# Hybrid streaming encoder step on 8 cores: score matmuls of the first head pair moved into the last projection, and a new order of the attention's pieces on TensorE

## The chip, the cores and the metric

The kernel runs on all 8 cores of one Trainium2 chip (trn2), each core with its own 128 rows of the prompt and one of 8 running streams. No core waits for another; all share the chip's HBM. The metric is device time in microseconds of the slowest core.

## The reference, cut to what matters

```python
h = rms_norm(x, norm_g[0])
qa, ka, va, fa, xb, yb, qc, kc, vc = jnp.split(h @ w_in, split_points, axis=-1)
logf = log_sigmoid(fa + b_forget)
o_fox  = fox_attention(qa, [hist, ka], [hist, va], [hist, logf])  # causal, score + c_q - c_k, c = cumsum(logf)
o_lru  = rglru_block(xb, yb, ...)                                 # conv, gates, linear scan, gelu gate
o_band = band_attention(qc, [hist, kc], [hist, vc], rel_table)    # 9 chunks of 64, relative bias, mask
x = x + rms_norm([o_fox | o_lru | o_band] @ w_out, norm_g[1])
h2 = rms_norm(x, norm_g[2])
gate, val = jnp.split(h2 @ w_up, 2, axis=-1)
x = x + rms_norm((gelu(causal_dwconv(gate)) * val) @ w_down, norm_g[3])
```

The prompt has 1024 rows of 1024 channels, a stream has 16 new rows over 256 cached ones, and each of the two attentions has 4 heads of 64 channels. All is float32.

## The kernel before, in words

The program is written out by hand, one instruction list for each engine, with semaphores between them; nothing is scheduled by a tool.

A core holds the activations turned (channels on partitions): 1040 columns, of which the last 146 are its own (2 halo rows, 128 prompt rows, 16 stream rows). First come the projections, `OUTS` on TensorE: the matmuls of fv, fk, bk and bv run in three passes over a split of the float32 operands into a high and a low half (`w_hi`, `w_lo`, `h_hi`, `h_lo`). The last of them is bv, the band values: 7 token tiles of 128 rows, in groups of 3, 3 and 1 (`BV_TILES`), 24 matmuls a tile (L1291), one PSUM bank a tile, alternately from bank 0 and bank 3. After each group ScalarE scales it out of PSUM (`take_band_values`, L667), which raises `out_used`.

Then comes the attention, in ten steps (`STEPS`): FX (fox rows of the stream and the halo), fox heads 1 to 4, BX (the same rows for the band), band heads 6 to 9. Heads go in pairs (`PAIRS`). A step is: scores on TensorE (`head_scores` L1403, or `scores` L1441, into PSUM banks 0 to 3; FX in 6 and 7), `take_scores` on VectorE (adds `cum_all` or `band_bias`, L1115, and finds the least), `exponent` on ScalarE (L601), `normalise` on VectorE (L1127, into `probs`), `turn_probs` on TensorE (64-wide transposes into banks 4 and 5, L1459, or L1452 and L1454), `turned_back` on ScalarE (into `probs_t`, L619, or `turned_x`, L611 and L612), `head_values` (L1489, L1494, L1497) or `values_x` (L1473) on TensorE into bank 6, and `take_output` on VectorE (L1137, L1139). Between these pieces TensorE runs `mix_out` (L1544), parts of the product with `w_out` for one 128-channel output tile `d`; the weights of `d` are `direct[d // 2]`.

GpSimd (POOL) has a short list: the causal mask is added to `cum_all` (L468); then, for each fox head s, `halo_columns(s)` (L479) copies the halo columns into `probs_t`, and `band_table` (L485) subtracts the mask from the bias table of the stream rows and of a band head. The list is in this order: halo 1, wait for `bias_loaded` (all four bias and mask loads), table x, table of head 0, halo 2, table of head 1, halo 3, table of head 2, halo 4, table of head 3. `head_values` of heads 1 and 2 waits for `halo_ready` of both.

All loads go out from SyncE in one written order. The bias and mask loads (L428 to L431, 1.96 MB together) wait until `out_done` has counted all of `OUTS`, that is until bv's last matmul is done, because their tiles, `probs` among them, lie over `h_hi` and `h_lo`, which bv reads. Behind them in the queue are `x_own`, `direct` 2 to 4 and the first four tiles of `w_down`. Tiles 2 to 5 of `direct` lie over `w_hi` and `w_lo`.

After the attention the up and down projections run on TensorE (L1630 and L1638) with no gap that a slice of the profile shows.

## Time and profile before

| what | value |
| --- | --- |
| time, three runs | 395.07, 395.35 and 442.29 us, median 395.35 |
| the profiled execution | 395.25 us, slowest core's span 393.5 us (core 7) |
| spans of the eight cores | 387.4 to 393.5 us |
| PE, DVE, ACT, POOL busy | 93%, 52%, 37%, 4% of the span |
| HBM read | 63.88 MB, 166 GB/s over the span |

The span runs from the first to the last instruction of core 7; 1.75 us of the execution's own time lie outside it. Times within the trace count from the span's start. PE is TensorE's matmuls, PEld its weight loads, DVE VectorE, ACT ScalarE, SPq the queue of SyncE, which issues the DMAs. A matmul of float32 counts as two in the profile.

### The profile page before, as it was taken

What the parts mean: (1) busy time and instruction counts of PE and PEld (TensorE: products, weight loads), DVE (VectorE), ACT (ScalarE), POOL (GpSimd) and SP (SyncE); (2) the same over time, 40 slices, a digit from 0 to 9 for tenths busy, and PEclk for the clock granted to TensorE, in tenths of its full rate; (3) what the DMA queues carried; (4) which work ended last, traced back from release to release, by engine and by line L of the source; (5) the groups of instructions that cost most, each with busy time, mean ns of one, the idle gap of its engine ahead of it and who ended that gap; (6) DMA issues with size and microseconds to landing.
All of it is one profiled execution on the core that took longest, in us unless ns stands there. A gap on an engine that the chain in (4) does not pass through costs nothing.

```text
span 393.5 us, 6849 instructions; the slowest of 8 cores (387.4 to 393.5 us)
## 1 busy us (share of the span) xinstructions
PE 365.3 (93%) x2873; PEld 340.8 (87%) x2873; DVE 203.1 (52%) x501; ACT 146.4 (37%) x257; POOL 14.7 (4%) x22
## 2 busy tenths in 40 slices
PE   1999999999999999999668999999999999999991
PEld 1889998998998998598457899899999999999990
DVE  2699777193597294641635337743423423423335
ACT  2595534867934856441624642300000000000032
POOL 0000000000000000001071000000000000000002
PEclk9999999999999999999869999999999999999997
DMA  7992025002200503550999638778888788730001
GB/s 165 306 333 96 11 100 215 2 0 108 107 2 9 188 19 108 215 213 24 301 323 342 221 132 308 291 230 254 267 283 268 246 289 264 245 136 0 2 7 60
DMA packets 14790, 65.82 MB, mean 167 GB/s; under 512 B 1936, under 2 KB 3732, under 8 KB 9768
## 3 DMA queue, kind: packets, MB, share of 16 engines
q1 hardware_dynamic: 14760, 65.38, 49.8%
q8 instruction: 23, 0.38, 0.4%
q14 instruction: 7, 0.06, 0.1%
HBM read 63.88 MB, written 1.50 MB: 166 GB/s over the span
## 4 chain that ended last, share of the span: by engine, by line
PE 86%; ACT 3%; DVE 3%; issue 3%; DMA 3%; SPq 1%; POOL 1%; DVEq 0%; POOLq 0%
PE PS L1630 23%; PE PS L1278 16%; PE PS L1291 12%; PE PS L1638 12%; PE PS L1337 4%; PE PS L1544 4%; PE PS L1521 3%; DMA x_in<-in_x 3%; PE PS L1260 2%; PE PS L1441 2%; PE PS L1489 1%; PE PS L1403 1%; PE PS L1351 1%; PE PS L1459 1%; ACT sq L544 1%
## 5 line engine op out<-in xcount | busy, mean ns | idle before, releaser
L1630 PE MATMUL PS<-x_g,direct 128*128 128x144 f32 (+1 forms) x496 | 63.9, 286 | 0.0
L1630 PEld LDWEIGHTS PS<-x_g,direct 128*128 128x128 f32 x496 | 62.3, 189 | 0.1
L763 ACT ACTIVATE conv<-conv 128x146 f32<-128x146 f32 x24 | 7.9, 327 | 121.4 <-DVE conv L1223 121.4
L1638 PE MATMUL PS<-f,dn 128*128 128x144 f32 x384 | 50.7, 286 | 0.9 <-DVE f L1230 0.9
L1638 PEld LDWEIGHTS PS<-f,dn 128*128 128x128 f32 x384 | 48.5, 190 | 1.1 <-issue 1.1
L1217 DVE TENSOR_TENSOR gate_pad<-PS,inverse 128x130 f32<-128x130 f32 x23 | 6.7, 293 | 71.8 <-PE PS L1630 71.8
L1630 PE MATMUL PS<-x_g,raw 128*128 128x146 f32 (+1 forms) x256 | 32.9, 286 | 0.0
L1630 PEld LDWEIGHTS PS<-x_g,raw 128*128 128x128 f32 x256 | 32.2, 189 | 0.0
L630 ACT ACTIVATE gate_r<-PS,par 64x348 f32<-64x348 f32 x24 | 13.2, 548 | 30.2 <-PE PS L1260 30.0
L1278 PEld LDWEIGHTS PS<-h_lo,w_hi 128*128 128x128 f32 x128 | 20.9, 188 | 1.6 <-issue 1.6
L1278 PE MATMUL PS<-h_lo,w_hi 128*128 128x384 f32 (+1 forms) x128 | 22.3, 328 | 0.0
L1278 PEld LDWEIGHTS PS<-h_hi,w_lo 128*128 128x128 f32 x128 | 20.9, 188 | 1.6 <-issue 1.6
L1278 PE MATMUL PS<-h_hi,w_lo 128*128 128x384 f32 (+1 forms) x128 | 22.2, 328 | 0.0
L1278 PE MATMUL PS<-h_hi,w_hi 128*128 128x384 f32 (+1 forms) x128 | 22.2, 328 | 0.0
L1278 PEld LDWEIGHTS PS<-h_hi,w_hi 128*128 128x128 f32 x128 | 20.9, 188 | 0.0
L1337 PE MATMUL PS<-h_hi,w_hi 128*128 128x384 f32 (+1 forms) x48 | 11.0, 367 | 9.9 <-ACT h_hi L536 9.9
L1291 PE MATMUL PS<-w_hi,h_hi 128*128 128x260 f32 (+1 forms) x128 | 18.4, 286 | 0.0
L1291 PEld LDWEIGHTS PS<-w_hi,h_hi 128*128 128x128 f32 x128 | 16.3, 188 | 2.2 <-issue 2.2
L1337 PEld LDWEIGHTS PS<-h_hi,w_hi 128*128 128x128 f32 x48 | 8.3, 211 | 11.3 <-issue 9.6
L1291 PE MATMUL PS<-w_lo,h_hi 128*128 128x260 f32 (+1 forms) x128 | 17.8, 281 | 0.0
L1291 PE MATMUL PS<-w_hi,h_lo 128*128 128x260 f32 (+1 forms) x128 | 17.8, 281 | 0.0
L1291 PEld LDWEIGHTS PS<-w_lo,h_hi 128*128 128x128 f32 x128 | 16.3, 188 | 0.0
(216 smaller groups left out, 578.7 us busy)
## 6 DMA issues: line engine op xcount, KB each, us to landing
direct<-in_wup SPq DMA_DIRECT2D x16, 1024.0 KB, 6.4
dn<-in_wdn SPq DMA_DIRECT2D x24, 512.0 KB, 5.8
raw<-in_win SPq DMA_DIRECT2D x8, 1024.0 KB, 6.1
raw<-in_wup SPq DMA_DIRECT2D x8, 1024.0 KB, 5.8
raw<-in_wo SPq DMA_DIRECT2D x2, 1024.0 KB, 8.3
cum_all<-cum_dram SPq DMA_DIRECT2D x1, 2048.0 KB, 8.9
direct<-in_wo SPq DMA_DIRECT2D x2, 1024.0 KB, 14.7
x_in<-in_x SPq DMA_DIRECT2D x4, 384.0 KB, 9.1
```

The source lines that it names most:

```text
L630: last = act.activation(dst[rows, cols], PS[src, bank, 0:LC], ACT.Sigmoid, bias=par[rows, bias + j:bias + j + 1])
L763: act.activation(conv[j % 3][:, :], conv[j % 3][:, :], ACT.Gelu_apprx_tanh).then_inc(gelu_ready, 1)
L1217: dve.tensor_tensor(g[:, 0:FH + OWN], gate[:, 0:FH + OWN], inv[1][:, 0:FH + OWN], ALU.mult)
L1260: last = pe.matmul(PS[out, bank, 0:LC], gate_w[lower, gate, j, lower], xconvs[j % 2][lower, LC * c:LC * (c + 1)], start=True, stop=True)
L1278: last = pe.matmul(out, weight(u, wp)[:, k, t * P:(t + 1) * P], halves[ap][:, k, cols], start=(m == 0 and k == 0), stop=(m == 2 and k == K ...
L1291: last = pe.matmul(out, halves[ap][:, k, cols], weight(u, wp)[:, k, 0:width], start=(m == 0 and k == 0), stop=(m == 2 and k == KD - 1))
L1337: last = pe.matmul(PS[:, 3 * t + g, 0:w], weight(0, wp)[:, k, t * P:(t + 1) * P], halves[ap][:, k, c0:c0 + w], start=(m, k) == (0, 0), sto ...
L1441: last = pe.matmul(flat[rows, cols], lhs, rhs, start=start, stop=stop, skip_group_check=True)
L1521: last = pe.matmul(PS[:, b0 + t, 0:N], w[:, k, t * P:(t + 1) * P], h_own[:, k, :], start=k == 0, stop=k == KD - 1)
L1544: last = pe.matmul(mixed_of(d), w[:, k, (d % 2) * P:(d % 2 + 1) * P], mix[:, k, :], start=(d % 3 == 0 or d == KD - 1) and k == BY_LRU[0], ...
L1630: last = pe.matmul(ps[:, side * N:N + side * NY], w[:, side, k, :], x1_g[:, k, cols], start=j > 0 and side == 0 and k == 0, stop=k == KD - ...
L1638: last = pe.matmul(down_of(d), dn[j % DOWN_RING][:, d * P:(d + 1) * P], f[j % 3][:, :], start=j == 0 and d % 3 == 0, stop=j == FT - 1, ski ...
```

## The change

- bv is done in two groups, of 3 and 4 token tiles. The second group's four tiles lie two to a bank in banks 4 and 5 (`BV_PLACES`), so that banks 0 to 3 are free.
- The scores of the first pair (heads 1 and 2) are issued within bv, after the first tile of the second group. They wait for the groups that used banks 0 to 3, not for all.
- The probabilities of that pair go to tiles of their own, `early_probs`, which lie over `w_hi[0]`, that is over `direct[2]`. So `direct[2]` is loaded later: behind the first `w_down` tiles, and after the third turn.
- `cum_all` is loaded and masked in two halves, two heads each; a head waits for its half only.
- VectorE takes the scores of the second pair before the output of FX. ScalarE has `exponent(1)` ahead of the last band values and `exponent(2)` behind them, and turns and exponents alternate.
- TensorE's pieces stand in a new order; the number of each kind is the same.

```diff
@@
-        ("fq", 0), ("bk", 0), ("bk", 1), ("bq", 0), ("bv", 0), ("bv", 1), ("bv", 2)]
+        ("fq", 0), ("bk", 0), ("bk", 1), ("bq", 0), ("bv", 0), ("bv", 1)]
...
-BV_TILES = [(0, 3), (3, 3), (6, 1)]
+BV_TILES = [(0, 3), (3, 4)]
+BV_PLACES = [[(0, 0), (1, 0), (2, 0)], [(4, 0), (4, 1), (5, 0), (5, 1)]]
...
+        with ExitStack() as s:
+            early_probs = [sb(f"early_probs{k}", [P, SEQ], F32, s) for k in range(2)]
...
-            return valid if s == FX else probs[s % 4]
+            return valid if s == FX else early_probs[s - 1] if s in PAIRS[0] else probs[s % 4]
...
                 elif r == 2:
-                    sp.wait_ge(out_done, NO)
+                    sp.wait_ge(probs_turned, 3)
...
-            sp.dma_start(cum_all[:, :, :], i["cum_dram"].partition_broadcast(P)).then_inc(cum_loaded, 16)
+            for k in range(2):
+                sp.dma_start(cum_all[:, 2 * k:2 * k + 2, :], i["cum_dram"][2 * k:2 * k + 2].partition_broadcast(P)).then_inc(cum_loaded[k], 16)
...
-            for r in range(2, RING - 1):
+            for r in (3, 4):
                 load_direct(r)
             for j in range(DOWN_RING // 2):
                 load_down(j)
+            load_direct(2)
...
+            exponent(1)
             take_band_values(1)
-            take_band_values(2)
+            exponent(2)
             turned_back(FX)
-            for pair in PAIRS:
-                if pair[0] == BX + 1:
-                    exponent(BX)
-                    turned_back(BX)
+            turned_back(1)
+            exponent(3)
+            turned_back(2)
+            exponent(4)
+            for s in PAIRS[1]:
+                turned_back(s)
+            exponent(BX)
+            turned_back(BX)
+            for pair in PAIRS[2:]:
...
-                    dve.wait_ge(cum_all_ready, 1)
+                    dve.wait_ge(cum_all_ready, h // 2 + 1)
...
+                elif (kind, j, part) == ("bv", 1, 0):
+                    head_scores(PAIRS[0])
...
                 if pair == PAIRS[0]:
-                    all_evacuated(pe)
+                    for out in (("fk", 1), ("fq", 0), ("bv", 0)):
+                        evacuated(pe, out)
...
-            head_scores(PAIRS[0])
...
+            pe.wait_ge(lru_done, LT)
+            pe.wait_ge(exp_ready, 1)
+            head_scores(PAIRS[1])
+            all_evacuated(pe)
             turn_probs(FX)
+            mix_out(0, BY_LRU)
             values_x(FX)
             turn_probs(1)
-            head_scores(PAIRS[1])
+            mix_out(1, BY_LRU)
             turn_probs(2)
-            pe.wait_ge(lru_done, LT)
-            mix_out(0, BY_LRU)
+            scores(BX)
             head_values(PAIRS[0])
             turn_probs(3)
-            scores(BX)
+            mix_out(2, BY_LRU)
             turn_probs(4)
-            mix_out(1, BY_LRU)
+            head_scores(PAIRS[2])
             head_values(PAIRS[1])
             turn_probs(BX)
-            head_scores(PAIRS[2])
-            mix_out(2, BY_LRU)
             values_x(BX)
```

TensorE at the end of bv, before. L1291 is a matmul of bv (three rows of x8 make a tile), L1403 the scores of heads 1 and 2:

```order
L1291 MATMUL PS<-w_hi,h_hi 128x256 x8
L1291 MATMUL PS<-w_lo,h_hi 128x256 x8
L1291 MATMUL PS<-w_hi,h_lo 128x256 x8
L1291 MATMUL PS<-w_hi,h_hi 128x256 x8
L1291 MATMUL PS<-w_lo,h_hi 128x256 x8
L1291 MATMUL PS<-w_hi,h_lo 128x256 x8
L1403 MATMUL PS<-kt_f,q 128x512 x4
```

The same place now, from the scores on (L1314 is bv, L1427 a pair's scores):

```order
L1427 MATMUL PS<-kt_f,q 128x512 x4
L1314 MATMUL PS<-w_hi,h_hi 128x256 x8
L1314 MATMUL PS<-w_lo,h_hi 128x256 x8
L1314 MATMUL PS<-w_hi,h_lo 128x256 x8
L1314 MATMUL PS<-w_hi,h_hi 128x256 x8
L1314 MATMUL PS<-w_lo,h_hi 128x256 x8
L1314 MATMUL PS<-w_hi,h_lo 128x256 x8
L1314 MATMUL PS<-w_hi,h_hi 128x256 x8
L1314 MATMUL PS<-w_lo,h_hi 128x256 x8
L1314 MATMUL PS<-w_hi,h_lo 128x256 x8
L1427 MATMUL PS<-kt_f,q 128x512 x4
```

The four score matmuls stand three tiles earlier; the first matmuls behind bv are now the scores of heads 3 and 4.

TensorE before, from `head_values` of heads 1 and 2 (L1489, L1497) to that of heads 3 and 4. L1459 is a turn, L1441 the scores of BX, L1544 a `mix_out`:

```order
L1489 MATMUL PS<-probs_t,v_f 64x130 x14
L1497 MATMUL PS<-probs_t,v_f 64x128 x2
L1459 MATMUL PS<-cst,probs 128x64 x16
L1441 MATMUL PS<-cache_k,q_x 64x256
L1441 MATMUL PS<-kt_b,q_x 64x512
L1441 MATMUL PS<-kt_b,q_x 64x128
L1441 MATMUL PS<-kt_b,q_x 64x512
L1441 MATMUL PS<-cache_k,q_x 64x256
L1441 MATMUL PS<-kt_b,q_x 64x128 x3
L1459 MATMUL PS<-cst,probs 128x64 x16
L1544 MATMUL PS<-mix,raw 128x146 x4
L1489 MATMUL PS<-probs_t,v_f 64x130 x14
```

The same stretch now (L1513 and L1521 are `head_values`, L1483 a turn, L1567 a `mix_out`, L1427 the scores of heads 6 and 7):

```order
L1513 MATMUL PS<-probs_t,v_f 64x130 x14
L1521 MATMUL PS<-probs_t,v_f 64x128 x2
L1483 MATMUL PS<-cst,probs 128x64 x16
L1567 MATMUL PS<-mix,raw 128x146 x4
L1483 MATMUL PS<-cst,probs 128x64 x16
L1427 MATMUL PS<-kt_b,q 128x512 x2
L1427 MATMUL PS<-kt_b,q 128x128 x2
L1513 MATMUL PS<-probs_t,v_f 64x130 x14
L1521 MATMUL PS<-probs_t,v_f 64x128 x2
L1476 MATMUL PS<-cst,probs 128x64 x3
L1478 MATMUL PS<-cst,probs 128x8 x5
```

The scores of BX are gone from behind the first `head_values`; a `mix_out` stands there, and the scores of heads 6 and 7 stand ahead of the second one.

TensorE before, from the turn of BX (L1452, L1454) to the turn of head 6; L1473 is `values_x`:

```order
L1452 MATMUL PS<-cst,probs 128x64 x3
L1454 MATMUL PS<-cst,probs 128x8 x5
L1403 MATMUL PS<-kt_b,q 128x512 x2
L1403 MATMUL PS<-kt_b,q 128x128 x2
L1544 MATMUL PS<-mix,raw 128x146 x4
L1473 MATMUL PS<-turned_x,cache_v 64x16 x4
L1473 MATMUL PS<-turned_x,v_b 64x16 x2
L1473 MATMUL PS<-turned_x,cache_v 64x16 x4
L1473 MATMUL PS<-turned_x,v_b 64x16 x2
L1459 MATMUL PS<-cst,probs 128x64 x10
```

The same stretch now (L1476 and L1478 are the turn of BX, L1497 is `values_x`):

```order
L1476 MATMUL PS<-cst,probs 128x64 x3
L1478 MATMUL PS<-cst,probs 128x8 x5
L1497 MATMUL PS<-turned_x,cache_v 64x16 x4
L1497 MATMUL PS<-turned_x,v_b 64x16 x2
L1497 MATMUL PS<-turned_x,cache_v 64x16 x4
L1497 MATMUL PS<-turned_x,v_b 64x16 x2
L1483 MATMUL PS<-cst,probs 128x64 x10
L1427 MATMUL PS<-kt_b,q 128x512 x2
L1427 MATMUL PS<-kt_b,q 128x128 x2
```

Scores and a `mix_out` between the turn of BX and its values are gone.

## Rows read from the trace of the kernel before

**Rows 1.** The page, 40 slices of the span: PE busy and granted clock, tenths.

```profile
PE   1999999999999999999668999999999999999991
...
PEclk9999999999999999999869999999999999999997
```

**Rows 2.** Cores of the profiled execution: span, mean granted clock.

```profile
core 3: 387.4 us, clock 0.991
...
core 7: 393.5 us, clock 0.981
```

**Rows 3.** Chain that ended last, core 7: start us, us, what.

```profile
187.70 8.32 issue
...
197.58 1.99 POOL band_bias L485
...
199.86 3.30 PE PS L1489 x28
...
203.58 1.03 PE PS L1459 x15
204.61 2.31 PE PS L1441 x13
206.91 0.66 PE PS L1459 x16
...
211.41 0.39 PE PS L1452 x3
...
216.14 0.53 PE PS L1459 x10
```

**Rows 4.** Timeline, core 7: start, us, engine, what [idle before, releaser].

```profile
183.67 0.33 SPq L428 DMA_DIRECT2D band_bias<-in_rel  x1
...
184.29 1.99 PE L1403 MATMUL PS<-kt_f,q 64*128 64x512 f32 x8 [0.66 <-ACT v_b L667]
...
196.05 1.53 POOL L485 TENSOR_TENSOR bias_x<-mask_x,bias_x 72x640 f32<-72x640 f32 x1 [8.35 <-DMA mask_x<-in_bmask_x]
...
199.86 3.30 PE L1489 MATMUL PS<-probs_t,v_f 128*64 128x130 f32 x28 [4.21 <-POOL probs_t L479]
```

**Rows 5.** Timeline, core 7: single pieces of the attention.

```profile
172.35 1.21 ACT L667 ACTIVATE v_b<-PS,inv_tok 128x256 f32<-128x256 f32 x3 [10.96 <-PE PS L1291]
...
194.38 1.26 PE L1544 MATMUL PS<-mix,raw 128*128 128x146 f32 x8
...
208.69 1.78 PE L1489 MATMUL PS<-probs_t,v_f 128*64 128x130 f32 x28
...
212.47 0.20 ACT L612 ACTIVATE turned_x<-PS 128x40 f32<-128x40 f32 x1
...
214.38 0.83 ACT L601 ACTIVATE probs<-probs,stat 128x640 f32<-128x640 f32 x1 [1.71 <-DVE stat L1115]
```

**Rows 6.** Timeline, core 7: DVE scales 128x1024, without and beside POOL.

```profile
189.03 0.75 DVE L1127 TENSOR_SCALAR probs<-probs,stat 128x1024 f32<-128x1024 f32 x1
...
198.29 1.98 DVE L1127 TENSOR_SCALAR probs<-probs,stat 128x1024 f32<-128x1024 f32 x1
```

**Rows 7.** Windows, core 7: us, PE, PEld, DVE, ACT, POOL busy (x), PEclk, DMA share, GB/s.

```profile
190.80:194.20 3.40, 3.40 (x22) 1.62 (x20) 0.70 (x3) 0.81 (x1) 0.00 (x0) 0.50 0.96 247
...
197.70:199.80 2.10, 0.00 (x0) 0.00 (x0) 2.06 (x3) 0.08 (x1) 2.10 (x3) 0.50 0.88 304
199.90:204.40 4.50, 4.50 (x48) 4.17 (x48) 0.67 (x2) 0.00 (x0) 2.48 (x3) 0.50 1.01 343
```

**Rows 8.** Timeline, core 3: the bias loads and what follows them.

```profile
182.37 0.33 SPq L428 DMA_DIRECT2D band_bias<-in_rel  x1
...
192.53 1.55 POOL L485 TENSOR_TENSOR bias_x<-mask_x,bias_x 72x640 f32<-72x640 f32 x1 [6.15 <-DMA mask_x<-in_bmask_x]
...
194.05 1.53 POOL L485 TENSOR_TENSOR band_bias<-band_mask,band_bias 128x640 f32<-128x640 f32 x1
...
195.87 0.33 PE L1489 MATMUL PS<-probs_t,v_f 128*64 128x130 f32 x2 [1.47 <-POOL probs_t L479]
```

More of the change, by code:

```diff
@@ L267, in encoder_step @@
         new_scanned = sem("new_scanned")
-        cum_stored, cum_loaded, cum_all_ready = sem("cum_stored"), sem("cum_loaded"), sem("cum_all_ready")
+        cum_stored, cum_loaded, cum_all_ready = sem("cum_stored"), [sem(f"cum_loaded{k}") for k in range(2)], sem("cum_all_ready")
         tables_ready, halo_ready = sem("tables_ready"), sem("halo_ready")
@@ L350, in probs_of, with bv_place @@
         def probs_of(s):
-            return valid if s == FX else probs[s % 4]
+            return valid if s == FX else early_probs[s - 1] if s in PAIRS[0] else probs[s % 4]
+        def bv_place(j, c):
+            bank, half = BV_PLACES[j][c]
+            return PS[:, bank, DH * half:DH * (half + 1)]
         block = ctx.enter_context(nc.Block())
@@ L464, in _ @@
             step = Chain(pool, pool_step)
-            pool.wait_ge(cum_loaded, 16)
-            own = cum_all[:, :, SEQ - OWN:SEQ]
-            pool.tensor_tensor(own, own, cst[:, C_CM:C_CM + P].rearrange("p (a c) -> p a c", a=1).to_broadcast([P, H, P]),
-                               ALU.add).then_inc(cum_all_ready, 1)
+            for k in range(2):
+                pool.wait_ge(cum_loaded[k], 16)
+                own = cum_all[:, 2 * k:2 * k + 2, SEQ - OWN:SEQ]
+                pool.tensor_tensor(own, own, cst[:, C_CM:C_CM + P].rearrange("p (a c) -> p a c", a=1).to_broadcast([P, 2, P]),
+                                   ALU.add).then_inc(cum_all_ready, 1)
             def halo_columns(s):
@@ L666, in take_band_values @@
                     tok = BK0 // P + t if t < 6 else 8
-                    last = act.activation(v_b[:, t, :], PS[:, 3 * (n % 2) + c, 0:DH], ACT.Copy, scale=inv_tok[:, tok:tok + 1])
+                    last = act.activation(v_b[:, t, :], bv_place(j, c), ACT.Copy, scale=inv_tok[:, tok:tok + 1])
                 last.then_inc(out_used[n % 2], 1)
@@ L1148, in _ @@
                     take_output(BX - 1)
-                for s in pair:
-                    take_scores(s)
+                if pair != PAIRS[1]:
+                    for s in pair:
+                        take_scores(s)
                 for s in pair:
                     normalise(s)
+                if pair == PAIRS[0]:
+                    for s in PAIRS[1]:
+                        take_scores(s)
                 take_output(pair[0] - 1)
@@ L1528, in _ @@
                     t0, nt = BV_TILES[j]
-                    tokens(u, DH, [(PS[:, b0 + c, 0:DH], token_tile(BK0 + P * (t0 + c) if t0 + c < 6 else NEW0))
+                    tokens(u, DH, [(bv_place(j, c), token_tile(BK0 + P * (t0 + c) if t0 + c < 6 else NEW0))
                                    for c in range(nt)], (kind, j))
```

## The prediction

> **What bounds the kernel now.** I read the page first. PE is busy in nearly every slice; only three slices near the middle, from about 187 to 216 us, fall to 6, 6 and 8 tenths, and the granted clock falls in two of them [rows 1]. This is the attention, and the change touches nothing else that takes TensorE's time. Before and behind it PE is full, so a microsecond won in the attention is won at the end, and nothing more can be won than this stage loses.
>
> Next the chain that ended last, within the stage. Its longest piece is 8.32 us of "issue", from 187.70 on, and behind it stand POOL's bias tables and then TensorE's values of heads 1 and 2 at 199.86 [rows 3]. The timeline says what the 8.32 us are: POOL begins table x at 196.05, released by the DMA of `mask_x`, and TensorE had been idle for 4.21 us when POOL's halo copy released it at 199.86 [rows 4]. The first of the four loads was issued at 183.67, when bv's last matmul was done [rows 4]. So the stage hangs on this: bv ends at 183.67, loads and queue take 12.38 us, table x and the table of head 0 take until 199.57 [rows 3], the halo copy follows, TensorE goes on at 199.86. That is 3.81 us from the landing, 16.19 in all. Call this point S: here TensorE starts the values of heads 1 and 2. What TensorE does before S is free as long as it ends before S. What stands behind S counts.
>
> **The change part by part.** The time is how much S moves, plus what the stretch from S to the turn of head 6 (216.14 [rows 3]) gains or loses, 16.28 us now. Behind that turn the order of TensorE is the same as before.
>
> *Scores within bv.* They take 1.99 us [rows 4] and now delay bv's end by as much. TensorE does not wait for them there: the group that used banks 0 to 2 is scaled out by 172.35 + 1.21 = 173.56 [rows 5], and the first tile of the second group ends a tile later, at about 172.35 + (183.67 - 172.35) / 4 = 175.2. But the bias loads wait for bv's last matmul, POOL's order has not changed, and the loads are the same 1.96 MB. So the loads are issued at 185.66 and S comes 1.99 us later. A part of the gain is paid here: +1.99.
>
> *POOL beside VectorE.* On core 7 the table of head 0 took 1.99 us [rows 3]; on core 3 the same instruction took 1.53 [rows 8]. On core 7 VectorE scaled 128x1024 beside it and took 1.98 us, where it takes 0.75 without POOL [rows 6]. In the new order the second pair is scaled long before the loads land, so I take the 1.53: -0.46. The bounds are 0 (it stays slow) and -0.50.
> The Trainium skill ("SBUF — State Buffer", "Who interferes with whom") says that VectorE in a two-port mode and GpSimd take one pair of ports as an exclusive lock. By that rule either of the two can be the one held up, but none is once they no longer overlap, which gives the same -0.46; the trace agrees in that both were longer. It would be 0 if VectorE still had such an instruction there.
> So S moves by +1.53, to 201.39.
>
> *What is moved ahead of S.* From 185.66 TensorE has the scores of heads 3 and 4 (1.99), the turns of FX, 1 and 2 (0.66 each at most at full clock [rows 3]), two `mix_out` (1.26 each [rows 5]), the values of FX (24 small matmuls, not over the 2.1 us that 32 larger ones take: 1.78 [rows 5] and a bit) and the scores of BX (2.31 [rows 3]). That is 10.9 us, done by 196.6. Waits on ScalarE between them may cost a microsecond or two; S is 4.8 us away, so I cost them at nothing. If that cover were gone (loads landing at once) they would be the next thing late. The wait of 0.66 us for ScalarE before the old scores [rows 4] goes, but it lay before S too: 0. The same holds for the halves of `cum_all`, for `early_probs` and for VectorE's earlier scores: they make the first two pairs ready sooner, and all of that is ahead of S: 0.
>
> *From S to the turn of BX.* Now: values of heads 1 and 2, a turn, scores of BX (2.31), a turn, which ends at 206.91 + 0.66 = 207.57 [rows 3]. In the changed kernel a `mix_out` of 1.26 [rows 5] stands where the scores of BX stood: -1.05. From there to the turn of BX at 211.41 it is 3.84 us now, and this is a chain over ScalarE (copy, two exponents) and VectorE (scale), not TensorE's work. It stays; the scores of heads 6 and 7 and the values of heads 3 and 4 fit within it. 0.
>
> *From the turn of BX to the turn of head 6.* Now 216.14 - 211.41 = 4.73 us, since the scores of heads 6 and 7 come only behind the turn of BX. In the changed kernel they are already there, and VectorE takes them while BX is turned. What binds then is ScalarE: its copies of BX end at 212.47 + 0.20 = 212.67, 1.26 us behind the turn's start [rows 5], and from an exponent's start (214.38 [rows 5]) to the turn that needs it it is 216.14 - 214.38 = 1.76 us. 1.26 + 1.76 = 3.02, so -1.71. If VectorE's scores come a little late it is some tenths less; 0 is the other bound, if nothing of it shows.
>
> *Clock.* On core 7 the granted clock was at half, 1.2 GHz, from before 197.7 to 204.4, that is for 4.5 us behind S [rows 7]; the values of heads 1 and 2 took 3.30 us there and 1.78 for heads 3 and 4 at full clock [rows 3, 5]. In the changed kernel TensorE is idle for 4.8 us or more before S, no less than now, so I expect the fall again and the same price: 0. Bounds: if the clock is back 2 us sooner or later, the work in between costs 1.0 us less or more.
>
> *Loads.* `direct[2]` goes out behind four `w_down` tiles; TensorE needs it for output tile 4, near the end of the attention, well behind the turn of head 6. I cost it at nothing. SyncE waits for the third turn ahead of S, and what is queued behind it (outputs, more of `w_down`, `direct[5]`) is wanted later still.
>
> Sum: 1.99 - 0.46 - 1.05 - 1.71 = -1.23. The profiled execution took 395.25 us, 1.75 of it outside the span, and gives 394.0; the median of the runs is 0.1 above it, so I forecast 394.1.
>
> **The rivals.**
> *A second fall of the clock (slower).* Behind the turn of BX TensorE's work gets thin: it waits for ScalarE's copies, does small matmuls, waits for head 6, where before there was a `mix_out` and a pair's scores. Near 190 us, in a stretch just as thin, the clock fell and stayed at half for 3.4 us [rows 7]. If it falls at the turn of head 6, TensorE's work there runs at half for 3.4 us, which costs 1.7 us: -1.23 + 1.7 = +0.5, so 395.8. It decides if the clock falls on the core that ends last. Against it: the idle pieces are under a microsecond each, and TensorE is still in work for over half of the time.
>
> *The loads land sooner.* The wait is not the same on all cores. On core 3 it is 192.53 - 182.37 = 10.16 us against 12.38 on core 7 [rows 4, 8], and core 3 went on at 195.87; its span is 6.1 us less [rows 2, 8]. If the loads of the slowest core took 10.2 us too, S would be 2.2 us earlier: 391.9. For it: the loads share HBM with the other cores. Against it: nothing in the change takes traffic away.
>
> *Nothing comes of it.* If POOL stays slow (+0.46) and the exponent of head 6 is late so that half of the last term is lost (+0.85), the sum is about 0: 395.3.
>
> *The wait for the loads does not bind.* If I read POOL's wait wrongly and TensorE could go on when its own work is done at 196.6, S would move by -3.3 and the clock would hardly fall, which the 1.52 us more for the values of heads 1 and 2 and the rest of the half-clock stretch price at about 2.2: -3.3 - 2.8 - 2.2 = -8.3, so 387. The rows on POOL speak clearly against it.
>
> **How the numbers follow.** Forecast 0.50, a second fall 0.17, sooner loads 0.15, nothing 0.15, no binding wait 0.03. The range is from 391.9 to 396.2: from the sooner loads to the second fall with 0.4 for a core that pays more. A measurement of this kernel can tell about 2%, 7.9 us, from no change. Only the last rival gives more, and no case is slower by that: faster 0.02, same 0.97, slower 0.01.
>
> **What would show it.** In the changed kernel's profile: the first bias load is issued at about 185.7; POOL starts table x some 12.4 us later; the table of head 0 takes 1.5 us; TensorE is idle for 5 to 6 us before the first values, released by POOL; there is no half clock near 190 but one around S; from S to the turn of BX it takes 10.5 us and from there to the turn of head 6 3.0. I am wrong if TensorE's wait before S is short or its releaser another, if the loads take other than 10 to 13 us, or if the clock falls once more near 215.

## The result, and the profile after

The changed kernel took 397.15 us (median of 12 runs, 395.54 to 398.28); the kernel before, run beside it, 395.6 us. The ratio is 1.0046 with a 95% interval of 1.0029 to 1.0062. I had forecast 394.1 with a range up to 396.2. The change made the kernel slower by about half a per cent, and the forecast had the wrong sign. Ratios here and below are of the executions near each kernel's fastest, and times such as 442.29 us are left out of them.

The profiled execution took 397.06 us. The page of the changed kernel, to be laid beside [rows 1]:

```profile
span 395.2 us, 6851 instructions; the slowest of 8 cores (387.7 to 395.2 us)
...
PE   2899999999999999999758999999999999999991
...
PEclk9999999999999999899968899999999999999998
```

The busy digits dip at the same place as before. The clock digits show more: before, they fell in two slices ahead of the last, and now in four. One is at 158 to 168 us (8), the others are the three from 197.6 to 227 us (6, 8 and 8). The slice ahead of 197 is full again, and behind 207 two are low that were not. The cores of the same execution, as [rows 2]:

```profile
core 3: 389.4 us, clock 0.985
...
core 7: 395.2 us, clock 0.974
```

The chain that ended last, core 7 (start us, us, what), as [rows 3]:

```profile
189.88 8.35 issue
...
198.27 1.53 POOL bias_x L496
199.79 1.49 POOL band_bias L496
...
201.57 3.30 PE PS L1513 x28
...
216.24 2.24 PE PS L1427 x5
...
219.01 2.05 PE PS L1567 x8
221.06 1.04 PE PS L1513 x16
```

Down to the first values it is the chain that the prediction followed. What is new stands below: five score matmuls of 2.24 us and a `mix_out` of 2.05 us, where one took 1.26 us before [rows 5].

The timeline of core 7 at the places that the prediction named (start, us, engine, what, idle before and releaser), as [rows 4]:

```profile
162.38 1.82 PE L1314 MATMUL PS<-w_hi,h_hi 128*128 128x256 f32 x8
164.00 1.91 PE L1314 MATMUL PS<-w_lo,h_hi 128*128 128x256 f32 x8
...
186.14 0.33 SPq L437 DMA_DIRECT2D band_bias<-in_rel  x1
...
198.27 1.53 POOL L496 TENSOR_TENSOR bias_x<-mask_x,bias_x 72x640 f32<-72x640 f32 x1 [8.38 <-DMA mask_x<-in_bmask_x]
...
201.57 3.30 PE L1513 MATMUL PS<-probs_t,v_f 128*64 128x130 f32 x28 [5.96 <-POOL probs_t L490]
...
212.40 0.40 PE L1476 MATMUL PS<-cst,probs 64*128 64x64 f32 x3 [0.72 <-DVE probs L1144]
...
213.71 0.48 PE L1497 MATMUL PS<-turned_x,cache_v 128*64 128x16 f32 x8 [0.52 <-ACT turned_x L623]
...
215.44 0.80 PE L1483 MATMUL PS<-cst,probs 64*128 64x64 f32 x10 [0.40 <-DVE probs L1144]
...
216.03 2.44 PE L1427 MATMUL PS<-kt_b,q 64*128 64x512 f32 x8
...
218.94 2.12 PE L1567 MATMUL PS<-mix,raw 128*128 128x146 f32 x8
...
220.99 1.11 PE L1513 MATMUL PS<-probs_t,v_b 128*64 128x130 f32 x16
```

And four stretches of core 7 (us, PE, PEld, DVE, ACT, POOL busy, PEclk, DMA share, GB/s), as [rows 7]:

```profile
186.20:200.20 14.00, 9.39 (x106) 6.82 (x106) 5.14 (x11) 7.20 (x14) 2.55 (x3) 1.00 0.82 246
200.30:207.00 6.70, 5.43 (x51) 5.01 (x52) 1.59 (x5) 0.62 (x1) 4.21 (x5) 0.50 0.98 320
207.10:213.80 6.70, 5.47 (x75) 4.27 (x73) 2.51 (x7) 3.38 (x9) 1.70 (x3) 1.00 1.00 360
213.90:220.70 6.80, 6.41 (x59) 5.14 (x57) 3.58 (x12) 3.87 (x9) 0.26 (x2) 0.50 1.02 323
```

The last line is the result in one row. TensorE went from 2.4 to 1.2 GHz at 213.9, just as its small matmuls on the values of BX began, and stayed there until 220.7, over the scores of heads 8 and 9 and a `mix_out`. In the kernel before, the values of heads 6 and 7 began 3.10 us after the turn of head 6, at 219.24:

```profile
219.24 1.11 PE L1489 MATMUL PS<-probs_t,v_b 128*64 128x130 f32 x16
```

The whole difference of core 7 between the two profiled executions, cut at the marks of the prediction:

| stretch, core 7 | before | after | difference | predicted |
| --- | --- | --- | --- | --- |
| start to first bias load issued | 183.67 | 186.14 | +2.47 | +1.99 |
| first bias load to table x | 12.38 | 12.13 | -0.25 | 0 |
| table x to first values (S) | 3.81 | 3.30 | -0.51 | -0.46 |
| S to turn of BX | 11.55 | 10.83 | -0.72 | -1.05 |
| turn of BX to turn of head 6 | 4.73 | 3.04 | -1.69 | -1.71 |
| turn of head 6 to values of heads 6, 7 | 3.10 | 5.55 | +2.45 | 0 |
| sum | | | +1.75 | -1.23 |

The first up matmul moved by the same 1.75 us, from 237.26 to 239.01, and the span by 1.7. At the turn of head 6 the changed kernel was still 0.70 us ahead (215.44 against 216.14); one step later it was 1.75 behind.

The second fall is not of one core. From the turn of head 6 to the values, seven of eight cores took 4.68 to 5.66 us, and only core 3 took 3.09. Before, all eight took 3.09 or 3.10.

### The profile page after: what moved, and what is told of

It reads as the page before. It is cut to its first block, busy times and chain, and to the rows that moved or that the text cites. A ratio compares the mean times of both kernels' runs of the same rounds, so it can differ in the third digit from the quotient of the medians.

```text
span 395.2 us, 6851 instructions; the slowest of 8 cores (387.7 to 395.2 us)
## 1 busy us (share of the span) xinstructions
PE 369.0 (93%) x2873; PEld 345.2 (87%) x2873; DVE 201.0 (51%) x501; ACT 145.7 (37%) x257; POOL 13.4 (3%) x23
## 4 chain that ended last, share of the span: by engine, by line
PE 87%; DVE 3%; ACT 3%; issue 3%; DMA 2%; POOL 1%; SPq 0%; DVEq 0%; POOLq 0%
PE PS L1655 23%; PE PS L1301 16%; PE PS L1314 12%; PE PS L1663 12%; PE PS L1360 6%; PE PS L1567 4%; PE PS L1545 3%; DMA x_in<-in_x 2%; PE PS L1281 2%; PE PS L1465 2%; PE PS L1513 1%; PE PS L1374 1%; PE PS L1427 1%; PE PS L1483 1%; ACT probs L612 1%
## 5 line engine op out<-in xcount | busy, mean ns | idle before, releaser
L1301 PEld LDWEIGHTS PS<-h_hi,w_hi 128*128 128x128 f32 x128 | 20.9, 188 | 0.0
L1314 PEld LDWEIGHTS PS<-w_hi,h_hi 128*128 128x128 f32 x128 | 16.8, 194 | 2.9 <-issue 2.9
L1314 PE MATMUL PS<-w_hi,h_hi 128*128 128x260 f32 (+1 forms) x128 | 19.1, 293 | 0.0
L1314 PE MATMUL PS<-w_lo,h_hi 128*128 128x260 f32 (+1 forms) x128 | 18.6, 290 | 0.0
L1314 PE MATMUL PS<-w_hi,h_lo 128*128 128x260 f32 (+1 forms) x128 | 18.0, 283 | 0.0
L1314 PEld LDWEIGHTS PS<-w_lo,h_hi 128*128 128x128 f32 x128 | 17.1, 197 | 0.0
L1314 PEld LDWEIGHTS PS<-w_hi,h_lo 128*128 128x128 f32 x128 | 16.6, 191 | 0.0
```

What stands on the lines that cost most here:

```text
L1301: last = pe.matmul(out, weight(u, wp)[:, k, t * P:(t + 1) * P], halves[ap][:, k, cols], start=(m == 0 and k == 0), stop=(m == 2 and k == K ...
L1314: last = pe.matmul(out, halves[ap][:, k, cols], weight(u, wp)[:, k, 0:width], start=(m == 0 and k == 0), stop=(m == 2 and k == KD - 1))
```

## The experiments

Each ran beside the kernel before, in three jobs, and each ratio is to the kernel before of the same job. A "mark" is a start of the table above, read from the profile on all eight cores. In the first job the kernel before took 407.4 us, so its times aren't compared with the others; its marks from the first bias load to the values of heads 6 and 7 are, since the granted clock there is 1.00 or 0.50 as elsewhere. "Unread matmuls" are extra matmuls whose result nobody reads: they write to PSUM columns that no other instruction uses at the time.

### Job 1: what each suspect costs

**fill_bx.** Unread matmuls around the turn of BX.

```diff
             head_values(PAIRS[1])
+            fill_small(3)      # unread, 128x74
             turn_probs(BX)
+            fill_small(3)
             values_x(BX)
+            fill_small(5)
             turn_probs(6)
```

> The changed kernel with matmuls nobody reads (128x74, into unused columns of bank 7) in TensorE's gaps around the turn of BX: 3 before it, 3 behind it, 5 behind the values of BX. Theory 1 (the second fall of the clock, at 213.9 us, is what made the change a loss): no fall there, from the turn of head 6 to the values of heads 6 and 7 it takes 3.1 us again and not 5.55, so 2.4 us less than the changed kernel, about 394.7, some 0.2% below before. Theory 2 (the two microseconds by which the bias loads go out later are the loss, the clock is noise): no difference to the changed kernel, 397.1.

Measured: ratio 1.0006 (0.9985 to 1.0027). On six of eight cores there was no fall behind the turn of BX, and the step from the turn of head 6 to the values took 3.09 to 3.10 us; on cores 3 and 5 the clock fell all the same (4.64 and 4.32). The fillers cost 0.59 us between the turns (3.63 for 3.04). So the second fall can be kept away by work alone. The ratio says less: it lies between the two theories (394.7 and 397.1 us are 0.998 and 1.004 of the kernel before), and the changed kernel itself did not run in this job.

**fill_s.** Unread matmuls in the idle time ahead of the first values.

```diff
             scores(BX)
+            fill_wide(5)       # unread, 128x512
             head_values(PAIRS[0])
```

> The changed kernel with five 128x512 matmuls nobody reads (into bank 2, about 4.5 us) between the scores of BX and the values of heads 1 and 2, where TensorE idles for 6 us. Theory 1 (the clock): no fall of the clock ahead of those values; they take 1.8 us and not 3.3, so 1.5 to 2 us less, about 395.3; the second fall stays and may come elsewhere. Theory 2: no difference, 397.1. If the filling reaches beyond the halo copy, it costs what it reaches.

Measured: 0.9965 (0.9937 to 0.9992). No core fell ahead of S, and S to the turn of BX took 8.40 to 8.41 us on all eight, where core 7 of the changed kernel took 10.83. The first fall costs 2.4 us there, more than the 1.5 to 2 us of the expectation. The second fall came on all eight cores (4.46 to 5.74). On cores where the tables were early the fillers ran on past the halo copy (S 5.13 us behind table x on core 1, not 3.8), which delayed cores that don't set the end.

**behind.** The scores of the first pair put back to where they were.

```diff
-                elif (kind, j, part) == ("bv", 1, 0):
-                    head_scores(PAIRS[0])
...
+            head_scores(PAIRS[0])
             pe.wait_ge(lru_done, LT)
```

> The changed kernel with the scores of heads 1 and 2 put back behind bv; all else as changed. Both theories: the bias loads go out 2.0 us earlier and so the values of heads 1 and 2 start 2.0 us earlier, at about 199.6. Theory 2 (that delay is the loss): 395.1, level with before, and no more. Theory 1: TensorE's idle time ahead of them is then under 2 us and the first fall of the clock goes too, 1.5 us more: 393.6.

Measured: 0.9977 (0.9953 to 1.0000). The bias loads went out sooner, but S did not follow everywhere: on cores 2, 3 and 6 it came 4.6 to 5.6 us behind table x, since TensorE itself was late there. Two of these cores, 2 and 3, had a fall of the clock near 187 to 189, behind the end of bv. No core fell between its first values and the turn of BX (8.40 to 8.77 us), as theory 1 has it, but six of eight fell behind that turn (4.56 to 5.60), and the ratio lies between the two theories. So the scores within bv are a trade: they delay the loads by 1.99 us, and fill a thin stretch.

**halo_after.** The halo columns of heads 1 and 2, and with them the first values, no longer wait for the bias tables.

```diff
-            for s in range(1, BX):
-                halo_columns(s)
-                if s == 1:
-                    pool.wait_ge(bias_loaded, 64)
-                    band_table("x")
-                band_table(STEPS[s][1])
+            halo_columns(1)
+            halo_columns(2)
+            pool.wait_ge(bias_loaded, 64)
+            band_table("x")
+            band_table(0)
+            halo_columns(3)
+            halo_columns(4)
+            for h in range(1, H):
+                band_table(h)
```

> The changed kernel with POOL's list in another order: halo copies 1 and 2 ahead of the wait for the bias loads, halo copies 3 and 4 ahead of the tables of heads 1 to 3. If the values of heads 1 and 2 wait for nothing but POOL's order, they start at about 196 and not 201.6, and the scores of BX are taken as soon as table x is there, about 199.8, so the turn of BX comes at 204.5 and not 212.4: up to 8 us less, 389 to 390. If something else holds them (the theory that the wait for the loads was misread), 396 to 397.

Measured: 0.9914 (0.9885 to 0.9944). POOL and TensorE in its timeline, core 7:

```profile
190.13 0.62 POOL L490 COPY probs_t<-turned_x 128x14 f32<-128x14 f32 x1 [13.01 <-ACT turned_x L626]
191.75 0.20 POOL L490 COPY probs_t<-turned_x 128x14 f32<-128x14 f32 x1 [0.99 <-PE PS L1500]
198.21 1.54 POOL L496 TENSOR_TENSOR bias_x<-mask_x,bias_x 72x640 f32<-72x640 f32 x1 [6.27 <-DMA mask_x<-in_bmask_x]
...
206.56 0.40 PE L1479 MATMUL PS<-cst,probs 64*128 64x64 f32 x3 [1.91 <-DVE probs L1147]
```

The first values began at 195.88, ahead of table x, with no wait for POOL. From the first bias load to the up matmuls it took 46.40 us on this core, the last 4.2 of them at a clock of 0.81, and 52.87 in the changed kernel. What bounds now is table x to the turn of BX, 8.35 us here and 8.35 to 9.2 on the others. The clock fell to half once in this stretch, at 204.1 to 208.1 on every core, behind the idle time ahead of that turn. The expected 389 to 390 us would have been about 0.985. Part of what is missing is that fall: the turn of head 6 to the values took 5.17 us on core 7, not 3.1.

### Job 2: the kernel itself, the thick order, and POOL's order in both

**after_again.** The changed kernel, unaltered.

> The changed kernel itself, as it is, so that the others of this job are compared with it on one chip: 0.4 to 0.6% above before. Of the stage: 3.04 us from the turn of BX to the turn of head 6, 4.6 to 5.6 from there to the values of heads 6 and 7 on most cores, with a fall of the clock.

Measured: 1.0028 (1.0005 to 1.0051). All eight cores fell behind the turn of BX (4.69 to 5.68 us to the values). The ratio is a little under the 0.4 to 0.6% that I expected, and its sign holds on a second set of runs.

**thick_bx.** The pieces that the change took from behind the turn of BX are put back there, the rest stays.

```diff
             turn_probs(3)
-            mix_out(2, BY_LRU)
             turn_probs(4)
-            head_scores(PAIRS[2])
             head_values(PAIRS[1])
             turn_probs(BX)
+            head_scores(PAIRS[2])
+            mix_out(2, BY_LRU)
             values_x(BX)
```

> The changed kernel, but with the scores of heads 6 and 7 and the mix_out of output tile 2 again between the turn of BX and its values, as before. Theory 1 (the thin stretch behind the turn of BX makes the clock fall): 4.7 us from the turn of BX to the turn of head 6, but 3.1 from there to the values of heads 6 and 7; the sum 7.8 and not 8.6, so 0.8 us less than the changed kernel, 0.2% above before or level. Theory 2 (the fall follows from the idle time ahead of the values of heads 1 and 2, or from anything else ahead of the turn of BX): the fall stays, 4.7 + 5.5, and the kernel is 1.7 us slower than the changed one.

Measured: 1.0052 (1.0030 to 1.0075). The gain that I expected did not come. No core fell behind the turn of BX (3.08 to 3.10 us), as the theory says. But TensorE was now thin earlier. Core 4, timeline and windows:

```profile
202.62 0.72 PE L1483 MATMUL PS<-cst,probs 64*128 64x64 f32 x16 [1.21 <-ACT probs_t L630]
204.46 2.72 PE L1513 MATMUL PS<-probs_t,v_f 128*64 128x130 f32 x28 [1.11 <-ACT probs_t L630]
206.95 0.65 PE L1521 MATMUL PS<-probs_t,v_f 128*64 128x128 f32 x4
```

```profile
202.60:204.40 1.80, 0.72 (x16) 0.60 (x16) 0.00 (x0) 1.02 (x2) 1.15 (x1) 1.00 0.98 321
...
205.20:208.40 3.20, 3.20 (x31) 2.75 (x27) 1.41 (x4) 0.72 (x2) 0.00 (x0) 0.50 1.02 368
```

From the turn of head 4 to the values of heads 3 and 4 TensorE now had 0.72 us of work in 1.80 us, and behind that the clock went to 1.2 GHz from 205.2 on. The matmuls that had filled this place were gone. S to the turn of BX took 10.8 to 11.9 us on six cores, and on cores 0, 3 and 5 the first half-clock stretch ran on without a break, so that the turns of BX and head 6 stood 4.87 to 5.07 us apart (5.11 on core 4), where 4.74 is the step at full clock. Cores 1, 4, 6 and 7 had a second half-clock stretch of their own, from between 205 and 207.3 on, and core 2 its only one from 201.6 on. So no core went through this place without half clock: the work was moved from one thin place to the other, and the fall moved with it.

**halo_before.** POOL's other order in the kernel before, with the edit of halo_after.

> The kernel before with POOL's list in the other order (halo copies 1 and 2 ahead of the wait for the bias loads, 3 and 4 ahead of the tables of heads 1 to 3), nothing else. If the change's new order of TensorE is of use only where POOL's wait does not hold it, this gains less than the same edit on the changed kernel gained (0.9% against before): TensorE reaches the values of heads 1 and 2 at 195.7, 4 us earlier, and the turn of BX comes 8.4 us behind table x (196.05), at 204.5 to 206, so 4 to 5 us less than before, 1.0 to 1.3%. If the order of TensorE matters more than the two microseconds by which bv ends earlier here, it gains less than 0.9%.

Measured: 0.9909 (0.9870 to 0.9949), but this number flatters. The ten times are of two kinds, four from 390.2 to 392.6 and five from 395.8 to 398.2 (and one of 428.4). In each of the five, one to three cores show a mean clock of 0.974 to 0.976 and a span of 392.8 us or more, the others 0.98 and above. The ratio leaves out four of these five. The median of all ten is 396.25, against 395.46 for the kernel before. In the profiled execution, one of the faster ones, the turn of head 6 to the values took 3.09 to 3.10 us on all cores, and the first values began at most 1.6 us behind table x, where it was 3.3 to 3.8 before. The turn of BX came 11.2 us behind table x on six cores and 9.7 on two, not 8.4 as I expected. So this order alone is worth some 4 us, as forecast, in the faster executions, and nothing in the others. That one more fall of the clock makes the difference is read from the mean clocks alone; no slower execution was profiled.

**halo_behind.** Both edits, halo_after and behind, in the changed kernel.

> The changed kernel with both edits: POOL's other order, and the scores of heads 1 and 2 behind bv. The bias loads go out 2.0 us earlier than in the changed kernel; table x and, 8.4 us behind it, the turn of BX do too. Against the same kernel with the scores within bv (0.9914 of before): 1.5 to 2 us less if table x binds the turn of BX, 0.987; no less if TensorE's own work binds by then. The fall of the clock behind the turn of BX stays.

Measured: 0.9941 (0.9914 to 0.9968), where I expected 0.987. In the profiled execution cores 0, 4, 5 and 6 needed 46.3 to 48.0 us from the bias loads to the up matmuls, cores 1 and 2 53.65 and 52.23. Two windows of core 2:

```profile
186.00:188.00 2.00, 0.68 (x4) 0.50 (x6) 1.80 (x6) 1.91 (x4) 0.00 (x0) 1.00 0.97 389
188.40:198.60 10.20, 10.20 (x82) 8.27 (x80) 3.81 (x9) 4.21 (x9) 3.39 (x4) 0.50 1.00 304
```

TensorE had little to do from 186 to 188, then worked for 10.2 us at 1.2 GHz, and was itself the late one for the first values. Behind the turn of BX cores 0, 4, 5 and 6 did not fall at all (3.09 to 3.10 us), which I had not expected either.

### Job 3: both falls taken away

**after_third.** The changed kernel again, as the measure for the other three of its job.

> The changed kernel once more, as the measure for the three below on the same chip. Theory (the change moves the first values late by some 1.7 us, gets 1.7 us back at the turn of BX, and loses 2.45 us to a fall of TensorE's clock behind that turn): ratio to before 1.003 to 1.005, turn of head 6 to values of heads 6 and 7 of 4.7 to 5.7 us on at least 7 of 8 cores (3.10 at the full clock). Rival (the loss belongs to the chip it was first seen on): ratio under 1.000 and 3.1 us there on most cores.

Measured: 1.0032 (1.0011 to 1.0053). All eight cores fell behind the turn of BX (4.63 to 5.67 us).

**fill_both.** The edits of fill_bx and fill_s together. No piece of the changed kernel is moved.

> The changed kernel with both sets of unread matmuls: five of 128x512 between the scores of BX and the first values, and eleven of 128x74 around the turn of BX and its values. Nothing else is touched; no piece is moved. Theory (each fall of the clock behind an idle stretch costs up to 2.45 us, and the fillers take both away): the first values to the turn of BX 8.4 us (10.8 in the changed kernel), turn of BX to turn of head 6 3.6, turn of head 6 to values 3.1 on most cores, so bias loads issued to the up matmuls 47.5 to 49 us on the late cores against 53 in the changed kernel, and a ratio to before of 0.988 to 0.993. Rival A (the time is set by the transfers of the weights of the up stage and not by TensorE here): the marks move but the ratio stays at 1.000 or above. Rival B (fillers beyond the halo copy delay the first values as much as the clock gives back): ratio 0.996 to 1.000, with the first values over 4.5 us behind table x.

Measured: 0.9948 (0.9931 to 0.9964), 393.67 us against 396.91 for the changed kernel beside it: 3.24 us less, for adding work. The page:

```profile
PE   1999999999999999999999999999999999999991
...
PEclk9999999999999999999998999999999999999997
```

On core 1, which is one of the late cores (S at 201.68), no stretch of the attention ran at half clock:

```profile
198.40:201.60 3.20, 1.84 (x5) 0.53 (x3) 0.00 (x0) 0.00 (x0) 3.20 (x4) 1.00 1.05 335
201.70:208.00 6.30, 6.28 (x92) 5.26 (x94) 1.59 (x5) 2.73 (x5) 4.66 (x5) 1.00 0.99 330
208.00:214.00 6.00, 6.00 (x88) 5.49 (x84) 4.51 (x13) 2.98 (x8) 0.66 (x2) 1.00 1.02 369
214.00:217.00 3.00, 3.00 (x40) 2.31 (x36) 1.58 (x5) 1.97 (x3) 0.00 (x0) 1.00 1.12 380
```

Its marks: S to the turn of BX 8.42, then 3.63, then 3.09, 48.55 us from the bias loads to the up matmuls. That is the theory's forecast. Cores 2, 3, 6 and 7 still fell once near the turn of BX (4.10 to 5.45 us to the values), so the step was not 3.1 us on most cores as forecast, which fits a ratio above the 0.993 that I gave as its upper end. Rival A is out, since the time followed the marks. Rival B holds only where the tables are early: cores 0, 2 and 4 began their first values 4.8 to 5.7 us behind table x.

**halo_after_fill.** POOL's other order and the small fillers, twelve, four and six of them.

> The changed kernel with POOL's other order (halo columns of steps 1 and 2 before the wait for the bias loads, so that the first values don't wait for the tables) and with unread matmuls of 128x74: twelve ahead of the turn of BX, four behind it, six behind the values of BX. Without the fillers this order measured 0.991 to before, with the clock halved behind the turn of BX on all cores (turn of head 6 to values 4.65 to 5.6 us). Theory: with the fillers that step is 3.1 us on at least six cores, bias loads issued to the up matmuls 43 to 44.5 us (45 to 46.5 without), ratio 0.984 to 0.989. Rival (the fall only moves to an earlier or later idle stretch, as when the scores of the third pair were put back behind the turn of BX): the step is 3.1 but the stretch from table x to the turn of BX is over 9.5 us (8.35 without fillers), ratio 0.990 to 0.993.

Measured: 0.9915 (0.9894 to 0.9936), 392.02 us. No better than halo_after, so the theory's 0.984 to 0.989 was missed, and the ratio is the rival's. The fillers took back what they gave. On core 0, where the tables were early, its timeline shows TensorE running without a gap into the turn of BX:

```profile
202.36 2.90 PE L1568 MATMUL PS<-cst 128*128 128x74 f32 x24
205.19 0.40 PE L1479 MATMUL PS<-cst,probs 64*128 64x64 f32 x3
```

so these 2.90 us set the turn there. On the late cores the turn of BX came 9.2 us behind table x, not 8.35, and cores 1, 2, 3 and 7 fell near 207 to 211 all the same. At 392.02 us (six runs) this is still the lowest median measured, below both kernels; that of halo_after can't be set beside it, since it comes from the slower first job.

**halo_behind_fill.** halo_behind with a few small fillers (two, two, three) around the turn of BX.

> POOL's other order, the scores of the first pair put back behind the last matmul of bv, and unread matmuls of 128x74 (two ahead of the turn of BX, two behind it, three behind its values). Without the fillers it measured 0.994 to before, with falls of the clock behind the turn of BX on some cores and near 188 on two. Theory (each fall costs what its core shows, the rest of the order is right): turn of head 6 to values 3.1 us on most cores, bias loads issued to the up matmuls 46 to 47 us where no fall is near 188, ratio 0.985 to 0.990. Rival (the fall near 188, behind the fences of bv, is what sets the slowest core, and fillers behind it do nothing): ratio 0.993 to 0.996, with at least one core at 51 us or more from the bias loads to the up matmuls.

Measured: 0.9945 (0.9923 to 0.9966), 393.75 us. The rival was right, in the ratio and in the marks. Seven cores took 46.3 to 47.9 us from the bias loads to the up matmuls, six of them with no fall at all from 182 us on, and their spans are 384.4 to 387.3 us. The eighth, core 2, fell at 190 behind an idle stretch, stayed at half for 10.2 us, fell again behind the turn of BX, and took 52.27. In its timeline:

```profile
188.86 2.73 PE L1428 MATMUL PS<-kt_f,q 64*128 64x512 f32 x8 [2.56 <-ACT early_probs L615]
```

Its span is 392.8 us, and that is the time of the kernel.

### The clock over all runs

The mean granted clock of the slowest core, averaged over the executions that the ratios rest on (the time is their median):

| kernel, job | time, us | clock of the slowest core |
| --- | --- | --- |
| before, job 2 | 395.2 | 0.9812 |
| after_again, job 2 | 396.8 | 0.9763 |
| thick_bx, job 2 | 397.5 | 0.9748 |
| before, job 3 | 395.4 | 0.9822 |
| after_third, job 3 | 396.9 | 0.9771 |
| fill_both, job 3 | 393.4 | 0.9848 |

0.9812 less 0.9763 is 0.49% of 394 us: the slowest core of the changed kernel loses 1.9 us more of full-speed time to the clock, and its time is 1.6 us longer. From after_third to fill_both it is 0.77%, 3.0 us, for 3.5 us of time. So the loss to the clock does not rest on one profile. The size is rough, since the mean counts every stretch alike, also one that costs no time: before, the half clock from 190.8 to 194.2 us [rows 7] lay ahead of S.

## Why the prediction was wrong

Its steps one by one:

- *Scores within bv, +1.99.* Right in kind. The loads went out 2.47 us later on core 7. Over the eight cores the mean start moved from 183.03 to 185.41, and was 185.19 and 185.07 in the two other profiles of the changed kernel, so 2.0 to 2.4. In the profile above, bv began 1.15 us sooner on core 7, but its first tile ran at half clock (1.82 and 1.91 us for rows that otherwise take 1.11 to 1.21), which cost about 1.5. Why bv began sooner I did not follow.
- *Loads, 12.38 us.* 12.13 measured on core 7. The rival of sooner loads did not come on the cores that end last (11.82 to 12.13 on cores 1, 5 and 7); on cores 0, 3, 4 and 6 the loads took 8.7 to 9.6 us, where they took 10.1 to 11.65 before.
- *POOL beside VectorE, -0.46.* Right: table of head 0 took 1.53 us, and table x to S 3.30, which is -0.51. By the Trainium skill ("SBUF — State Buffer", "Who interferes with whom") neither engine is held up once the two don't overlap; the trace agrees, with 1.53 us for the table of head 0 and no VectorE operation beside it. On cores 0, 3, 4 and 6, where the loads landed sooner, table x to S stayed at 3.80 to 3.81.
- *What is moved ahead of S, 0.* Right: TensorE was idle for 5.96 us before S and POOL released it. The half clock near 190 was gone, as forecast (1.00 from 186.2 to 200.2).
- *S to the turn of BX, -1.05.* Right at full clock. Cores 4 and 6 had no fall there and took 8.40 us, where the five cores of before without a fall there took 9.42 to 9.45. On core 7 it was -0.72, since its half clock reached 5.5 us past S (201.57 to 207.08), not 4.5.
- *Turn of BX to turn of head 6, -1.71.* Right: -1.69 (3.04 where I said 3.02). The chain over ScalarE's copies and exponent was read correctly from before.
- *Clock, 0.* **This term failed.** I took it that the clock would behave as before around S and that nothing else would happen, and listed the second fall as a rival with a chance of 0.17. It came on seven of eight cores, and on all eight in two further profiles. A fall near 215 is also what the prediction names as a sign of being wrong. It took +2.45 us on core 7, as much as the two gains of the attention gave together (0.72 and 1.69 make 2.41). Of the 2.98 us between the forecast sum and the measured one on core 7, 2.45 are this term, 0.48 the later start and 0.33 the longer first stretch at half clock; the other terms take 0.28 off. Around S the clock behaved as before on core 7 only roughly, and not over the cores: before, three of eight fell there (cores 2, 5 and 7), in the changed kernel six, and all eight in its two further profiles.

The rival's price was mis-sized too. I took 3.4 us at half clock and 1.7 us from it, and so a range that ends at 396.2. That fits the cores where the stretch was 3.4 us: cores 2, 4 and 6 took 4.68 to 4.69, 1.59 more than 3.10. On cores 0, 1, 5 and 7, with the three that end last among them, the stretch was 6.8 us and the price 2.45 to 2.56. And I argued against it that each idle piece was under a microsecond. That was true (0.72, 0.52 and 0.40 us) and no protection: between the turns TensorE had only 64-, 16- and 8-wide pieces, and the scores and `mix_out` that used to stand between them were the matmuls of full width. The Trainium skill ("TensorE: Matmul & The Clock Gate", "A second HAM failure mode: psum-queue depth-cycling") tells of a kernel in which short idle times between groups of matmuls made the clock go to and fro. The trace agrees in that: 0.50 from 213.9 on, behind idle pieces of 0.72 and 0.52 us.

What the runs show of the cause:

- The fall follows the thin stretch behind the turn of BX, since unread matmuls there take it away on most cores (fill_bx, six of eight), and so does putting the old pieces back (thick_bx, eight of eight).
- It is the clock that costs the time, since fill_both, which moves no piece, took 3.24 us off. Core 1 there, without either fall, took 48.55 us from the bias loads to the up matmuls, 4.3 less than core 7 of the changed kernel: 2.4 of them lie ahead of the turn of BX, where before falls too, and 1.9 behind it (2.45 less 0.59 for the fillers).
- The whole times do not tell the two falls apart. fill_s, with the second fall on all eight cores, measured 0.9965 and fill_both 0.9948, and the intervals overlap; that of fill_bx (0.9985 to 1.0027) overlaps with two of the three of the changed kernel. That the second fall turned the gain into a loss is read from the marks: before no core had it, and the changed kernel's three profiles show it on seven, eight and eight.
- In the two orders tried, the same matmuls stood in the one place or the other, and thick_bx shows that both places are thin without them. With work added, the gain was there (fill_both).

The other rivals: *loads land sooner* and *nothing comes of it* did not happen; *the wait for the loads does not bind* is wrong for this kernel, as the 5.96 us of idle time and halo_after show.

What stays open: why the clock falls on one core and not on another with the same order of work. In halo_behind_fill one core of eight fell near 190, behind 2.56 us of idle time, and the median of the eight spans was 385.3 us where that execution took 394.64. Which core it is changes from run to run.

## What to carry to other kernels

A reorder that shortens a chain by taking matmuls out of a wait can also take away what keeps TensorE's clock up there. Before counting the gain, list for each wait what TensorE still does in it, and price a fall of the clock, on the slowest core, by the work that would run at 1.2 GHz and sets the time (here 2.45 us of a stretch of 6.8). Where a thin stretch can't be avoided, a few unread matmuls in it can be cheaper than the fall (0.59 us against 2.45 here), but too many reach past the wait and cost what they give. And look at what a copy waits for: in this kernel letting two halo copies go ahead of a wait for loads, a few lines, was worth more than the whole reorder (halo_after 0.9914, the changed kernel 1.003 to 1.005, each to the kernel before beside it).

## What I had not expected of the hardware

- With eight cores, a fall on any one sets the kernel's time. halo_before seems to show it as two kinds of times about 6 us apart, with one to three cores at a mean clock near 0.975 in the slower ones.
- A half-clock stretch can end and be followed by another within 7 us (200.3 to 207.0 and 213.9 to 220.7 on core 7), and can be as long as 13.7 us without a break (core 0 of thick_bx, 200.5 to 214.1).
- The first job was slower: 407.4 us for the kernel before, where it took 395.4 in the others. Most of the loss is not in the attention but in the up and down matmuls, where TensorE had next to no gap. Core 7 of halo_after, then of the changed kernel in its own run:

```profile
245.00:365.00 120.00, 119.61 (x882) 119.42 (x882) 42.90 (x163) 8.38 (x23) 0.00 (x0) 0.90 0.61 220
```

```profile
245.00:365.00 120.00, 119.14 (x967) 118.95 (x966) 49.02 (x180) 10.29 (x27) 0.00 (x0) 1.00 0.66 229
```

Within that stretch of halo_after the granted clock was 1.00 in some windows and 0.81 in others:

```profile
274.00:278.00 4.00, 4.00 (x29) 4.00 (x29) 1.23 (x5) 0.00 (x0) 0.00 (x0) 0.81 0.51 188
278.00:282.00 4.00, 4.00 (x34) 4.00 (x34) 0.84 (x4) 0.33 (x1) 0.00 (x0) 1.00 0.76 281
```

The Trainium skill ("TensorE: Matmul & The Clock Gate", "Seeing it yourself") tells of a current limit that takes a die to 13/16 of the clock once three of its cores run dense matmuls. The 0.81 here fits that fraction. But in the profile of the changed kernel all eight cores ran the same stage at 1.00, so it does not always come, and times of different jobs can't be laid side by side. The first and the third job ran on a chip of the same number, the one at 407.4 us and the other at 395.4, so whether this is the chip or its state at the time stays open.
